# First weights ahead of the small loads, block 0's x read once, and a few slots moved, in an 8-core two-layer decoder kernel

**Trace summary.** How to read it: one execution, slowest core, us unless ns; L and a number is a source line. 1 busy time by engine, 2 the same in 40 slices (tenths; PEclk the granted TensorE clock), 3 DMA queues, 4 the chain that set the end, 5 groups by cost and what they waited for, 6 DMA issues and landing times.

```text
span 865.7 us, 14880 instructions; the slowest of 8 cores (855.6 to 865.7 us)
## 1 busy us (share of the span) xinstructions
PE 774.5 (89%) x4645; PEld 456.5 (53%) x4716; DVE 577.3 (67%) x893; ACT 479.0 (55%) x743; POOL 360.7 (42%) x321
## 2 busy tenths in 40 slices
...
GB/s 177 176 159 122 203 171 204 185 162 169 107 206 93 98 176 195 171 147 120 120 145 219 89 167 181 171 162 110 152 109 204 138 177 52 96 1 0 1 25 171
DMA packets 103021, 119.79 MB, mean 138 GB/s; under 512 B 2464, under 2 KB 97568, under 8 KB 102944
## 3 DMA queue, kind: packets, MB, share of 16 engines
...
q1 hardware_dynamic: 24128, 39.40, 15.1%
...
## 4 chain that ended last, share of the span: by engine, by line
PE 46%; DVE 20%; DMA 10%; issue 10%; ACT 8%; POOL 3%; DVEq 1%; ACTq 0%; POOLq 0%; SPq 0%
PE ps L901 12%; PE ps L868 8%; PE ps L948 7%; PE ps L879 6%; DMA stg<-a_pk 4%; PE ps L918 4%; PE ps L926 4%; DVE XC L1441 4%; DVE THI L1494 4%; DMA vw<-a_pk 3%; DVE GU L1399 3%; PE ps L853 2%; DMA x<-xa 2%; DVE TH L1395 2%; DVE xa L1308 2%
## 5 line engine op out<-in xcount | busy, mean ns | idle before, releaser
L879 PE MATMUL ps<-hTA,stg 128*128 128x512 bf16 x1002 | 232.1, 382 | 10.6 <-DVE TH L1395 7.1
L879 PEld LDWEIGHTS ps<-hTA,stg 128*128 128x128 bf16 x1024 | 98.7, 98 | 127.0 <-issue 18.0
L774 POOL TENSOR_TENSOR vn<-TH,GU 128x512 bf16<-128x512 f32 x64 | 86.4, 1350 | 131.1 <-DVE TH L1406 131.1
L1441 DVE SCALAR_TENSOR_TENSOR XC<-ps,par_sb,XC 128x511 f32<-128x511 f32 x144 | 107.7, 748 | 15.9 <-DVE XC L1433 0.5
L901 PE MATMUL ps<-stg,vn 128*128 128x256 bf16 x1024 | 114.7, 273 | 2.8 <-DMA stg<-a_pk 1.6
L901 PEld LDWEIGHTS ps<-stg,vn 128*128 128x128 bf16 x1024 | 100.0, 98 | 16.2 <-issue 3.5
L918 PE MATMUL ps<-hTB,winB 128*128 128x512 bf16 x365 | 88.3, 381 | 9.4 <-DVE XC L1441 6.5
L926 PE MATMUL ps<-hTB,winB 128*128 128x512 bf16 x376 | 89.4, 385 | 2.3 <-DVE TG L1468 1.7
L684 POOL DMA_DIRECT2D stg<-a_pk x56 | 52.1, 932 | 78.7 <-PE ps L901 31.5
L789 POOL TENSOR_TENSOR AQ<-AT 128x512 f32<-128x512 f32 x42 | 48.4, 1167 | 73.0 <-ACT AT L1108 73.0
L1395 DVE SCALAR_TENSOR_TENSOR TH<-TH,ps 128x512 f32<-128x512 f32 x64 | 43.7, 683 | 46.8 <-ACT TH L1140 46.8
...
## 6 DMA issues: line engine op xcount, KB each, us to landing
...
xa<-x SPq DMA_DIRECT2D x40, 512.0 KB, 9.3
...
x<-xa SPq DMA_DIRECT2D x12, 512.0 KB, 10.3
...
out<-xa SPq DMA_DIRECT2D x12, 512.0 KB, 7.3
vw<-a_pk POOLq DMA_DIRECT2D x4, 1024.0 KB, 23.3
rt<-x SPq DMA_DIRECT2D x4, 512.0 KB, 9.4
```

Source lines behind the costliest of these rows:

```text
L774: e.tensor_tensor(out=vn[:, :, cc * 128:(cc + 1) * 128], in0=TH[cc % 2][:, :].rearrange("p (j t) -> p j t", j=4), in1=GU[cc % 2][:, :].rea ...
L879: ins = e.matmul(b[:, :], lhsT=wt[:, h, dk, n0:n0 + 128], rhs=hTA[:, dk, :], start=(dk == 0), stop=(dk == 7))
L1441: ins = e.scalar_tensor_tensor(out=xc_buf(m)[:, sh:512], in0=x_bank(m)[:, 0:512 - sh], scalar=par[:, P_CW + t * 12 + c:P_CW + t * 12 + c + 1],
```

**Old kernel.**

| | us |
|---|---|
| median of 3 runs | 873.62 |
| lowest, highest | 870.09, 877.39 |
| the profiled execution, its own time | 867.4 |
| its span (slowest core, core 2) | 865.7 |
| the span of the fastest core (core 0) | 855.6 |

**Reference program.**

```python
# layer A (gMLP spatial gating), chunks of 128 positions, 8 groups
u, v, g = split(rms_norm(x, w0) @ w_in, 3)            # each 2048 wide
v = layer_norm(gelu(v))
s = einsum('gts,bnsgc->bntgc', tril(w_s), v) + b_s    # w_s: [8 groups, 128 t, 128 s]
x = x + (gelu(u) * s * silu(g)) @ w_out
# layer B (RG-LRU), width 1536
xb, g = split(rms_norm(x, w1) @ w_in, 2)
xc = causal_conv4(xb); r, i = sigmoid(gates(xc))
h = linear_scan(a(r), sqrt(1 - a*a) * i * xc)
x = x + (h * silu(g)) @ w_out
return rms_norm(x, w_f)
```

**Change tried.** Nine edits, in four groups.

At the start: ACT and DVE begin with the norm of block 0 (square, square, scale, square, scale, ...) and compute the constants `k1`, `k2`, `ba`, `bx` afterwards. SP issues the spatial weights and the bias when `vw[1]` has landed, not `vw[0]` (`WS_AFTER = 1`). The host hands w_s over source-first, [s, g, t], so a partition reads 4 KB in one piece straight into `wcT_f`; POOL masks it there, and the eight PE transposes and the two DVE copies are gone. The row sums move from slot 10 to slot 8.

Block 0's x: the scaled tiles go to a buffer of their own (`xs0`, on the space of `AQ`, `THI` and `TG`, idle then), so x stays in `xa` and the residual is added to it there, as two pieces of 256 columns. The four quarter loads of block 0 are gone. Block 1's x is loaded into `xs0`, and block 0's norm for layer B reads rows.

Later loads of the next x: `X_AFTER` from (4, 6, 7, 8) to (7, 8, 11, 11), in blocks 0 and 1.

Slots: the transposes of the next block's x, from 32, 32, 33, 34 to 32, 33, 34, 35 (`A_NORM`); layer B's squares from 40, 41, 41, 41 to 37, 40, 41, 41 and its last scaling from 47 to 46 (`B_NORM`); the second input product of layer B beside block 2, from slot 11 to slot 10 (`X_K`); two loads of `winB` from slots 44 and 51 to 43 and 47.

```diff
-X_K = (..., (8, 11, 12, 14, 17, 20, 22, 24, 27, 29, 31, 33), ...
+X_K = (..., (8, 10, 12, 14, 17, 20, 22, 24, 27, 29, 31, 33), ...
...
-WIN_AT = {34: 0, 44: 1, 51: 2, 54: 3}
+WIN_SLOTS = (34, 43, 47, 54)
+WIN_AT = dict(zip(WIN_SLOTS, range(4)))
...
-X_AFTER = (4, 6, 7, 8)
-WT_SLOT, RS_SLOT = 8, 10
+X_AFTER = (7, 8, 11, 11)
+RS_SLOT = 8
+WS_AFTER = 1
...
+    xs0 = Region(at_at + 8192).take("xs0", [128, 4, D], F32)
...
-            e.dma_start(out=xa[:, 1 + j, :], in_=src[r:r + 128, :]).then_inc(d_x[j], 16)
+            to = xs0[:, j, :] if (kind, tb) == ("A", 1) else xa[:, 1 + j, :]
+            e.dma_start(out=to, in_=src[r:r + 128, :]).then_inc(d_x[j], 16)
...
-        w.wait_ge(d_vw[0], 16)
-        e.dma_start(out=ws_raw[:, :, :], in_=a_w_s_d.rearrange("g t s -> t g s")).then_inc(d_ws, 16)
+        w.wait_ge(d_vw[WS_AFTER], 16)
+        e.dma_start(out=wcT_f[:, :, :], in_=a_w_s_d).then_inc(d_ws, 16)
...
-            if s < 2:
+            if s == 1:
                 load_quarter(s, 0)
...
-            for q in (1, 2, 3):
+            for q in (1, 2, 3) if s else ():
...
-                if s == 0 and k == WT_SLOT:
+                if s == 0 and k == RS_SLOT:
+                    w.wait_ge(s_const, 3)
                     w.wait_ge(s_mask, 1)
                     for half in range(2):
-                        b = bank(("W", half))
-                        for i in range(4):
-                            ins = e.transpose(out=b[:, i * 128:(i + 1) * 128],
-                                              in_=ws_raw[:, half * 4 + i, :], identity=ident[:, :])
-                        ins.then_inc(s_wsT, 1)
-                if s == 0 and k == RS_SLOT:
-                    w.wait_ge(s_const, 3)
-                    for half in range(2):
-                        w.wait_ge(s_wcf, half + 1)
                         b = bank(("RS", half))
...
-                w.wait_ge(d_xq[q], 16 * (s + 1))
+                if s:
+                    w.wait_ge(d_xq[q], 16 * s)
```

More of the change, by code:

```diff
@@ L353, in build_program @@
     U = Region(at_at)
-    ws_raw = U.take("ws_raw", [128, 8, 128], F32)
     wcT_f = U.take("wcT_f", [128, 8, 128], F32)
     bs_b = U.take("bs_b", [128, 8, 128], F32)
+    xs0 = Region(at_at + 8192).take("xs0", [128, 4, D], F32)
     U = Region(xc_at)
@@ L497, in final_group, with in_rows, in_quarters, rows @@
         return tb if tb < 3 else 3 + j
-    def rows(kind, j):
+    def in_rows(j):
+        return xa[:, 1 + j, :].rearrange("p (q n) -> p q n", q=4)
+    def in_quarters(j):
+        return xa[:, 0:4, j * 256:(j + 1) * 256]
+    def rows(kind, tb, j):
         if kind == "B":
-            return xa[:, 0:4, j * 256:(j + 1) * 256]
-        return xa[:, 1 + j, :].rearrange("p (q n) -> p q n", q=4)
+            return in_quarters(j) if tb else in_rows(j)
+        if tb == 1:
+            return xs0[:, j, :].rearrange("p (q n) -> p q n", q=4)
+        return in_rows(j)
     def scaled(kind, tb, j):
@@ L508, in scaled @@
             return xs3[:, j, :].rearrange("p (q n) -> p q n", q=4)
-        return rows(kind, j)
+        if (kind, tb) == ("A", 0):
+            return xs0[:, j, :].rearrange("p (q n) -> p q n", q=4)
+        return rows(kind, tb, j)
     def result(tb, j):
@@ L514, in result @@
             return rt[j // 2][:, j % 2, :].rearrange("p (q n) -> p q n", q=4)
-        return rows("B" if tb == 3 else "A", j)
+        return in_quarters(j) if tb == 3 else in_rows(j)
     def result_part(tb, q, jp):
@@ L590, in spill @@
             w.wait_ge(s_rA, 8 * s + 2 * q + 2)
-            e.dma_start(out=quarter(x1_d, s, q),
-                        in_=xa[:, q, :].rearrange("p (j n) -> p j n", j=4)).then_inc(d_sp[q], 16)
+            from_ = xa[:, q, :].rearrange("p (j n) -> p j n", j=4) if s else xa[:, 1:5, q * 256:(q + 1) * 256]
+            e.dma_start(out=quarter(x1_d, s, q), in_=from_).then_inc(d_sp[q], 16)
         def transposed(kind, tb, j):
@@ L1072, in norm_sq @@
                 w.wait_ge(junk_by[0], junk_by[1])
-            e.activation(out=junk[:, :].rearrange("p (q n) -> p q n", q=4), in_=rows(kind, j), func=AF.Square,
+            e.activation(out=junk[:, :].rearrange("p (q n) -> p q n", q=4), in_=rows(kind, tb, j), func=AF.Square,
                          accum_out=ss[:, q:q + 1]).then_inc(s_sq, 1)
@@ L1086, in norm_scale @@
                     w.wait_ge(d_sp[t], 16 * (tb + 1))
-            e.activation(out=scaled(kind, tb, j), in_=rows(kind, j), func=AF.Identity,
+            e.activation(out=scaled(kind, tb, j), in_=rows(kind, tb, j), func=AF.Identity,
                          scale=rstd[:, q:q + 1]).then_inc(s_xs, 1)
@@ L1115, in act_program @@
         e.activation(out=k1[:, :], in_=k1[:, :], func=AF.Ln, bias=1.0).then_inc(s_k, 1)
-        for j in range(4):
-            norm_sq("A", 0, j)
-        for j in range(4):
-            norm_scale("A", 0, j)
         def units_of_A(g):
@@ L1337, in carry @@
                             op=ALU.add).then_inc(s_hca, 1)
+        for j in range(4):
+            norm_ms("A", 0, j, 1)
+        for j in range(4):
+            norm_evac("A", 0, j)
         w.wait_ge(s_k, 2)
@@ L1344, in dve_program @@
                         op0=ALU.mult).then_inc(s_kb, 1)
-        for j in range(4):
-            norm_ms("A", 0, j, 1)
-        for j in range(4):
-            norm_evac("A", 0, j)
         w.wait_ge(s_z, 1)
@@ L1358, in units_of_A @@
                            in_=vn[:, j, nb * 512:(nb + 1) * 512]).then_inc(s_bn, 1)
-                if s == 0 and k == WT_SLOT + 1:
-                    for half in range(2):
-                        w.wait_ge(s_wsT, half + 1)
-                        e.tensor_copy(out=wcT_f[:, half * 4:(half + 1) * 4, :].rearrange("p g t -> p (g t)"),
-                                      in_=bank_of[("W", half)][:, :]).then_inc(s_wcf, 1)
-                    w.wait_ge(s_wcf, 2)
+                if s == 0 and k == RS_SLOT + 1:
+                    w.wait_ge(s_mask, 1)
                     e.tensor_copy(out=wcT[:, :, :], in_=wcT_f[:, :, :]).then_inc(s_wc, 1)
-                if s == 0 and k == RS_SLOT + 1:
                     w.wait_ge(d_bs, 16)
```

45 lines of the change are left out of this document (27 added, 18 removed).

**Outcome.** Run time went down by 0.63%.

The changed kernel took 867.59 us (median, 862.67 lowest), the kernel before 873.62: ratio 0.9937 with a 95% interval of 0.9921 to 0.9952, 0.6% faster. These are 20 executions of each kernel. In some executions of either kernel the cores of one die show a lower clock and the time is up to 938.36; medians here are over all executions, ratios, intervals and mean spans over those without it. The forecast was 867.1. Where the gain comes from is another matter: the forecast put nearly all of it on the small loads, and the runs, taken together, put it on the x that is read once.

A forecast was written before the change was run, and what follows sets the result against it. PE, busy 89% and waiting on DMA landings, was taken as the bound. Core 2: -7.0 - 1.3 + 0.9 = -7.4; core 3 then slowest, span -6.5, so 873.6 - 6.5 = 867.1 us, range 861.5 to 872.5.

The forecast's parts named there:

- signs that the prediction set for being wrong: Row sums wait; core 2's U/G start moves under 5 us; new PE waits, block 0 slots 29-31 or block 2 gates.
- Norm first: Start of block 0, core 2: first transposes 2 to 3 us earlier, vw0 lands as before, worth nothing.
- The small loads: Block 0: weights and bias land about 9 and 11 us after issue; PE's vw2 wait falls from 6.2 to 2.4.
- The step to U/G: Block 0, core 2: U/G starts at 52.5 instead of 59.55, 7.0 us earlier, counted whole in the sum.
- Block 0's x once: Block 0's U/G: 7.9 to 10.1 us less queued before a stg chunk, so PE's 1.27 wait goes: 1.3 us gained.
- Rival (c): In U/G the DMA engines remain the pace, chunks come only 3 us earlier: -2, 871.5 us; chance 0.09.
- POOL at the first O product: Block 0: with one transposition instead of two ahead, PE waits about 0.9 longer for POOL: a loss of 0.9 us.
- X_AFTER, 0: Block 0, slot 29: squares delayed 1 to 2 us, covered by PE's buffered banks: 0, bounds 0 to 2.
- The turn to block 1: Norm released by the last spill, no faster, so PE's wait of 2.35 us stays: 0, bounds -1 to +0.5.
- X_K, 0 with bounds of -1 to +2: Beside block 2: scans put 2.9 us ahead of v's normalisation, covered by 6.4 us of slack before its reader.
- B_NORM and the winB slots, 0: Layer B's norm: one square moves ahead of one gelu, 0, bounds -1 to +0.5; winB slots change nothing.

The follow-up runs named there:

- small loads only: The kernel before with only the new spatial-weight and bias loads and row sums at slot 8, block 0's x still read twice: 867.45 us, ratio 0.9995.
- all old slots: The changed kernel with A_NORM, B_NORM, X_K and the winB slots put back as in the kernel before: 861.40 us, ratio 0.9932.

**Why the prediction was right, and where it was not.**

**The total** was right: -6.5 forecast, -6.0 between the medians. That it came so close is partly luck. The profiled spans, from which the sum was made, moved by 4.6 and not 6.5 (861.1 where 859.2 was forecast, on core 5 and not core 3), core 2 by 4.8 instead of 7.4, and terms that failed made each other good. What bounds the kernel in block 0 was right, but the sum gave the gain to the wrong term. Two of the signs that the prediction set for being wrong came: U/G moved by 4.9 us on core 2, less than 5, and PE shows a new wait at slot 30 of block 0, for a chunk and not for the squares that were feared there.

**Norm first, "worth nothing".** Right in size (0.9942 with it, 0.9938 without). The text on core 2 was half the story: the transposes did come 3 us earlier, but behind the longer stand (4.52 us) the first V products ran at half clock, 3.57 instead of 1.89 (3.4 to 3.6 on every core; before on three of eight), and what that cost went into a shorter wait for vw2.

**The small loads.** The landings were right (9.3 and 10.8 for 9 and 11), the wait was 0 to 2.0 for 2.4, full clock on seven of eight cores and the lost transposes as forecast, the mask in time. The step to U/G was mis-sized: 4.9 us on core 2 instead of 7.0. There vw2 came at 39.15 and not at 36.7 (on core 5 at 37.9), which is more than the difference; PE itself was ready for it only at 37.2, not at 34.3, since V0 began 0.6 later and ran at half clock. The step that failed comes behind it: that the 7.0 us reach the end. Alone the small loads are worth 0.0 (small loads only).

**Block 0's x once, 1.3 us from the stg wait.** This failed. The wait did not go: it is 0.6 to 2.0 us on 6 of 8 cores, on core 2 one chunk later. And the term is not 1.3 but most of the 5: with the new small loads in place the kernels with and without it stand at -5.6 and 0.0. The prediction counted the 7.9 to 10.1 us of DMA time that leave, then used it only to clear one wait, as if the chunks kept up with an earlier PE anyway. They don't: with the loads still there all eight cores waited 1.7 to 3.7 us at a time. In the changed kernel the DMA share stays at 0.98 or more from 4 us to past 110, except between 66 and 72 on some cores. Rival (c), "all eight cores pull together" at the DMA engines' pace, had the mechanism, with the price of the wrong term.

**POOL at the first O product, 0.9.** Right in the wait: 2.09 for 2.1. What was missed is the clock behind it, 1.65 us more on 22 of 48 cores.

**X_AFTER, 0.** Right as far as the runs tell. Its cost was sought at the squares; what the rows show is at the chunks.

**The turn to block 1.** Near enough: 2.0 to 3.6 us over the cores, 2.4 to 4.0 before, in the mean 0.6 less.

**X_K, 0 with bounds of -1 to +2.** By the waits just outside, -1.2 us; X_K was not undone by itself. The prediction watched the normalisation of v, which had the cover that it gave. The gain is elsewhere. First PE of core 2 before, then ACT of that core before.

```profile
425.66 0.38 PE L936 MATMUL ps<-XCB,waB 128*128 128x512 bf16 x1 [0.85 <-ACT XCB L1217]
```

```profile
417.65 0.60 ACT L1207 ACTIVATE TG<-ps 128x512 f32<-128x512 f32 x1 [1.57 <-POOL yTB L720]
418.88 0.60 ACT L1207 ACTIVATE TG<-ps 128x512 f32<-128x512 f32 x1 [0.63 <-POOL yTB L720]
...
424.77 0.63 ACT L1217 ACTIVATE XCB<-XC 128x512 bf16<-128x512 f32 x1
```

ACT of core 2 after.

```profile
414.44 0.59 ACT L1212 ACTIVATE TG<-ps 128x512 f32<-128x512 f32 x1
416.07 0.60 ACT L1212 ACTIVATE TG<-ps 128x512 f32<-128x512 f32 x1 [1.04 <-PE ps L935]
...
421.60 0.63 ACT L1222 ACTIVATE XCB<-XC 128x512 bf16<-128x512 f32 x1
```

POOL's product y of the same pair, core 2 before and after.

```profile
416.29 2.49 POOL L720 TENSOR_TENSOR yTB<-THI,TG 128x512 bf16<-128x512 f32 x2
```

```profile
406.55 2.94 POOL L729 TENSOR_TENSOR yTB<-THI,TG 128x512 bf16<-128x512 f32 x2 [4.87 <-PE ps L957]
```

DVE of core 2 after, for the earlier trace rows.

```profile
397.51 1.28 DVE L1499 TENSOR_TENSOR_SCAN THI<-AT,hstate,THI 128x512 f32<-128x512 f32 x1
...
402.06 2.98 DVE L1389 TENSOR_SCALAR vn<-vn,lrstd,nmr 128x2048 bf16<-128x2048 bf16 x4
```

The scan ends some 10 us earlier, so POOL's product y (which reads scan and gate, and begins 9.7 us earlier) frees its gate buffer earlier, ACT no longer stands for POOL, its conversion to XCB is in time and PE's 0.85 us at 425.66 is gone. The next wait for XC shrinks too, from 1.27 to 0.96. The pair stands at 0.85 and 1.27 in all three kernels with the old X_K (before, all old slots, small loads only), and at none and 0.93 to 0.96 in those with the new that were read beside them; with 0.85 and 0.32 less that is the -1.2. The normalisation of v itself begins when it did (402.06 for 402.25), on a core that is 1.5 us ahead by then: the scans did eat into its cover, but not through it.

**B_NORM and the winB slots, 0.** They were never undone alone. Rows show one thing of B_NORM: PE's wait of 0.46 us for DVE at the transposes of layer B's norm in blocks 2 and 3, on most cores of the kernels with the old table, is on no core of those with the new. No gain in the total could be told apart.
